# Hybrid encoder trunk on eight cores: band mask multiplied on GpSimd, x and h moved through one paced list, head norm of the mLSTM in six stages, constants loaded between pieces of x

**Trace summary.** One profiled execution on the slowest core, in us unless ns is written; L12 is line 12 of the kernel. 1 busy time (PEld: TensorE's weight loads), 2 busy tenths in 40 slices (PEclk: granted clock), 3 DMA queues, 4 the chain that ended last, 5 costly groups with the idle time before them and its releaser, 6 DMA issues.

```text
span 5989.6 us, 91519 instructions; the slowest of 8 cores (5964.7 to 5989.6 us)
## 1 busy us (share of the span) xinstructions
PE 5614.4 (94%) x28266; PEld 2613.6 (44%) x28832; DVE 2810.3 (47%) x5247; ACT 2154.8 (36%) x4078; POOL 1561.4 (26%) x2136
## 2 busy tenths in 40 slices
PE   6999898977999999999999999999999899999999
PEld 2444343433444444444444444444444444444444
DVE  2524436555445445444444454453545656455232
ACT  2123543435343244333443242442444433223221
POOL 1012303433112243332211233432312333222110
PEclk9999999998999999999999999999999999999999
DMA  5647645455556454456746444554855544576455
GB/s 125 131 78 162 159 69 97 82 122 144 112 113 117 71 90 78 87 108 132 193 98 127 76 84 76 90 109 71 216 118 112 104 79 85 107 170 123 74 92 114
DMA packets 327691, 657.91 MB, mean 110 GB/s; under 512 B 111792, under 2 KB 180016, under 8 KB 321072
## 3 DMA queue, kind: packets, MB, share of 16 engines
q0 software_dynamic: 124992, 398.38, 41.4%
q1 hardware_dynamic: 202224, 253.63, 13.7%
HBM read 925.98 MB, written 124.26 MB: 175 GB/s over the span
## 4 chain that ended last, share of the span: by engine, by line
PE 80%; DVE 6%; DMA 4%; ACT 4%; issue 4%; POOL 1%; SPq 1%; DVEq 0%; ACTq 0%; POOLq 0%
PE ps L194 79%; ACT p2s L208 3%; DMA u_s<-xT 2%; DVE p2s L214 2%; DVE p2s L211 1%; POOL p2s L211 1%; ACT tring L208 1%; SPq L132 1%; DMA p2s<-qr_s 1%; PE ps L198 1%; DMA cf_s<-cf 1%; DVE xT L214 0%; DVE actS L211 0%; DMA p2s<-u_s 0%; ACT L208 0%
## 5 line engine op out<-in xcount | busy, mean ns | idle before, releaser
L194 PE MATMUL ps<-hH,wring 128*128 128x512 bf16 x14312 | 3302.1, 384 | 64.7 <-ACT tring L208 22.6
L194 PEld LDWEIGHTS ps<-hH,wring 128*128 128x128 bf16 x14656 | 1425.8, 99 | 1717.6 <-issue 133.1
L194 PE MATMUL ps<-actS,wring 128*128 128x512 bf16 x7304 | 1672.1, 381 | 25.2 <-DVE actS L211 15.5
L208 ACT ACTIVATE tring<-ps 128x512 f32<-128x512 f32 (+1 forms) x1104 | 653.6, 594 | 1765.8 <-PE ps L194 1667.8
L211 DVE TENSOR_TENSOR actS<-ps,tring 128x512 bf16<-128x512 f32 x685 | 472.7, 691 | 1354.5 <-PE ps L194 967.7
L194 PEld LDWEIGHTS ps<-actS,wring 128*128 128x128 bf16 x7488 | 722.9, 98 | 844.4 <-issue 39.6
L214 DVE SCALAR_TENSOR_TENSOR xT<-ps,xT 128x512 f32<-128x512 f32 x640 | 440.9, 690 | 550.9 <-PE ps L194 539.8
L211 POOL TENSOR_TENSOR nacc<-nacc,nsq 128x512 f32<-128x512 f32 x360 | 430.4, 1196 | 695.4 <-ACT nsq L208 684.2
L211 POOL TENSOR_TENSOR p2s<-p2s 128x520 bf16<-128x520 bf16 (+2 forms) x256 | 314.4, 1231 | 923.0 <-DVE p2s L234 452.4
L208 ACT ACTIVATE p2s<-p2s 128x128 bf16<-128x128 f32 (+1 forms) x672 | 300.8, 448 | 669.5 <-DVE p2s L214 425.7
L214 DVE SCALAR_TENSOR_TENSOR tring<-tring,ps 128x512 f32<-128x512 f32 x275 | 189.0, 688 | 421.4 <-PE ps L194 327.5
(11 more groups left out here) (79 smaller groups left out, 3105.2 us busy)
## 6 DMA issues: line engine op xcount, KB each, us to landing
wring<-wgu POOLq DMA_DIRECT2D x352, 512.0 KB, 5.8
wring<-wd POOLq DMA_DIRECT2D x264, 352.0 KB, 4.7
x_s<-xT SPq DMA_DIRECT2D x64, 512.0 KB, 7.8
xT<-x_s SPq DMA_DIRECT2D x64, 512.0 KB, 16.0
wring<-wga POOLq DMA_DIRECT2D x64, 384.0 KB, 4.9
wring<-wgm POOLq DMA_DIRECT2D x64, 384.0 KB, 5.6
wring<-wo POOLq DMA_DIRECT2D x48, 512.0 KB, 6.6
wring<-wu POOLq DMA_DIRECT2D x32, 512.0 KB, 9.3
```

Of the source, the lines that this page charges most:

```text
L194: return self.op("pe", lambda e: e.matmul(out, lhsT, rhs, start=start, stop=stop), reads=reads, writes=writes, inc=inc)
L208: return self.op("act", lambda e: e.activation(out=out, in_=in_, func=func, **kw), reads=reads, writes=writes)
```

**Timings so far.**

| what | value |
|---|---|
| time, median of 3 | 5999.13 us (5993.56 to 6959.18) |
| profiled execution | 5991.27 us, span 5989.6 us (cores 5964.7 to 5989.6) |
| TensorE (PE) busy | 5614.4 us, 94% |
| VectorE (DVE) busy | 2810.3 us, 47% |
| ScalarE (ACT) busy | 2154.8 us, 36% |
| GpSimd (POOL) busy | 1561.4 us, 26% |
| granted clock of TensorE, cores | 0.977 to 0.979 |
| chain of waits, share of PE | 80% |
| DMA | 657.91 MB, mean 110 GB/s |

**Reference program.**

```python
D_MODEL, BATCH, SEQ, DEPTH = 1024, 16, 2048, 2      # D_FF = 2816
for l in range(DEPTH):
    x = x + 0.5 * swiglu(rms_norm(x, ffn1_norm[l]), ffn1_w_gate[l], ffn1_w_up[l], ffn1_w_down[l])
    h = rms_norm(x, mix_norm[l])
    proj = h @ w_in[l]
    qa, ka, va, qm, km, vm, om, gm, gmerge = jnp.split(proj, split_idx, axis=-1)
    # A: 8 query heads, 2 key heads of 64, QK norm, partial rotary; token i sees |i - j| <= 128,
    #    in blocks of 128 queries against the previous, the own and the next block of keys
    y_a = windowed_gqa_with_sink(qa, ka, va, attn_sink[l])
    # B: 4 heads of 128; conv and silu on q and k; forward and backward scans in chunks of 128
    y_m = bidirectional_mlstm(qm, km, vm, om, gm, mlstm_gate_bias[l], mlstm_out_norm[l])
    #    its end: h = h_fwd + h_bwd; h = (h - mean) * rsqrt(var + eps) per head; times sigmoid(om)
    g_a, g_m = jnp.split(jax.nn.sigmoid(gmerge), 2, axis=-1)
    x = x + (g_a * (y_a @ w_branch_attn[l]) + g_m * (y_m @ w_branch_mlstm[l])) @ w_out[l]
    x = x + 0.5 * swiglu(rms_norm(x, ffn2_norm[l]), ffn2_w_gate[l], ffn2_w_up[l], ffn2_w_down[l])
    x = rms_norm(x, block_out_norm[l])
```

**Patch.**

- Attention: the mask of the previous and the next block was added to the scores in PSUM by a second matmul (identity times a tile of 0 and -30000). It is now a 0/1 mask that GpSimd multiplies into the probabilities after the exponential, in place. Queries and keys are loaded by ranges of 512 tokens, all heads in one DMA.
- x and h: saves, stores and loads go into one list `dq`, in pieces of 512 KB for x (512 KB for h, in halves), from which the main loop takes one at every second dense unit, or at every one when the list holds over 14. `dq_need` empties the list up to a tag.
- Head norm of the mLSTM: its three parts (sum and squares; statistics and normalised tile; transpose) become six, one step apart or two, with buffers of their own, and the last ones of a head are emitted among the steps of the next head.
- Start: the constants are issued between the four pieces of the first x tile, the weights of the first units wait for x, and the first FFN begins with one half of the token tile, whose other half is normed after two units.
- The rate of phase 2 is from 0.92 of the pass's cost less 41 where it was 20; some steps count for 0.8, 1.6, or hold the generator for 6 to 9 us of dense work. The ring of work tiles has 7 slots where it had 8.

```diff
-               ("mprev", 512), ("mnext", 512), ("maskF", 128), ("maskB", 128)):
+               ("maskF", 128), ("maskB", 128)):
...
-        def load_consts():
-            evs = []
-            for key, dst, src in (("cst0", cb, cb_d), ("cst1", par, par_d), ("cst2", cf, cf_d)):
-                evs.append(c.dma("sp", key, dst[:], src[:, :], writes=[Buf(key)]))
-            cstB.writers = evs
+        def load_consts(k):
+            key, dst, src = (("cst0", cb, cb_d), ("cst1", par, par_d), ("cst2", cf, cf_d))[k]
+            cstB.writers.append(c.dma("sp", key, dst[:], src[:, :], writes=[Buf(key)]))
...
-        AHEAD = NW - 2
+        ahead = [NW - 2]
+        wdep = {}
...
+                c.dma("pool", f"w{sl}", wslot[sl][:, 0:n], src, reads=wdep.get(q, ()), writes=[wslotB[sl]])
...
+        dq = []
+
+        def dq_add(tag, f):
+            dq.append((tag, f))
+
+        def dq_step():
+            if dq:
+                dq.pop(0)[1]()
+
+        def dq_need(tag):
+            while any(t == tag for (t, _) in dq):
+                dq_step()
...
+        def load_x(V, s, t5, now=False):
             src = x_d[s, t5].rearrange("p (k t) -> p k t", k=8)
-            for q in range(parts):
-                c.dma("sp", f"lx{V.slot(t5)}_{q}", V.x(t5)[:, q * w:(q + 1) * w], src[:, q * w:(q + 1) * w],
-                      writes=V.xb(t5)[q * w:(q + 1) * w])
+
+            def mk(q):
+                def f():
+                    c.dma("sp", f"lx{V.slot(t5)}_{q}", V.x(t5)[:, 2 * q:2 * q + 2], src[:, 2 * q:2 * q + 2],
+                          writes=V.xb(t5)[2 * q:2 * q + 2])
+                return f
+            for q in range(4):
+                if now:
+                    yield mk(q)()
+                else:
+                    dq_add(("lx", s, t5), mk(q))
+
+        def delayed(n, tags, g):
+            for _ in range(n):
+                yield
+            for tag in tags:
+                dq_need(tag)
+            yield from g
...
+                units = [(jj, sub) for jj in range(HJ) for sub in range(2)]
+                if head is not None and half == 0:
+                    units = [(jj, sub) for sub in range(2) for jj in range(4)] + units[8:]
+                    ahead[0] = NW - 4
+                got = {}
+                for ui, (jj, sub) in enumerate(units):
+                    if jj not in got:
+                        got[jj] = wget(("gu", f, l, half * HJ + jj))
+                    ws, wB = got[jj]
+                    if head is not None and half == 0:
+                        if ui == 2:
+                            head()
+                        if ui == 7:
+                            ahead[0] = NW - 2
...
+        def read_x(V, s, t5):
             z = SC[s]
-            c.dma("sp", f"lx{V.slot(t5)}_{q}", V.x(t5)[:, 2 * q:2 * q + 2], z.x[t5][:, 2 * q:2 * q + 2], reads=[z.xB[t5][q]],
-                  writes=V.xb(t5)[2 * q:2 * q + 2])
+
+            def mk(q):
+                def f():
+                    c.dma("sp", f"lx{V.slot(t5)}_{q}", V.x(t5)[:, 2 * q:2 * q + 2], z.x[t5][:, 2 * q:2 * q + 2], reads=[z.xB[t5][q]],
+                          writes=V.xb(t5)[2 * q:2 * q + 2])
+                return f
+            for q in range(4):
+                dq_add(("lx", s, t5), mk(q))
...
+            if xg[0] is not None:
+                need(xg[0])
+            for tag in xg[1]:
+                dq_need(tag)
             if t == 0:
-                merge_load(V, s, 1)
+                merge_load_h(s, 1, now=True)
+                merge_load_y(V, s, 1)
             else:
                 alias(V.xb(3), yaB + ymB)
-                for q in range(4):
-                    read_x(V, s, 3, q)
-            need(xg)
+                read_x(V, s, 3)
+                dq_need(("lx", s, 3))
...
+        def norm_apply(V, sub, l, fast):
+            j = {}
+            yield from norm_pe(V, sub, j, True) if fast else norm_stats(V, sub, j)
+            for k, f in enumerate(apply_ops(V, sub, "g_ffn1", l, j, hH[sub], hHB[sub])):
+                f()
+                if k % 2:
                     yield
 
-        def prologue0(V, s, l, jobs):
-            first = V is views[0]
+        def prologue0(V, s, l):
+            for _ in range(6):
+                yield
             for sub in range(2):
-                load_x(V, s, sub, 4 if first else 1)
-            if first:
-                load_consts()
-            else:
-                for _ in range(6):
-                    yield
-            for sub in range(2):
-                yield from norm_pe(V, sub, jobs[sub], True) if first else norm_stats(V, sub, jobs[sub])
-                for k, f in enumerate(apply_ops(V, sub, "g_ffn1", l, jobs[sub], hH[sub], hHB[sub])):
-                    f()
-                    if k % 2:
-                        yield
+                yield from norm_apply(V, sub, l, False)
+
+        def first_loads(V, s):
+            for k, _ in enumerate(load_x(V, s, 0, now=True)):
+                if k < 3:
+                    load_consts((0, 1, 2)[k])
+            for _ in load_x(V, s, 1, now=True):
+                pass
+            wdep[0] = V.xb(0)
+            for k in range(1, 6):
+                wdep[k] = V.xb(1)
...
-                    c.mm(bk[kvh][0][:, :], kr[pr, ks], qr[pr, :, qs], start=True, stop=(j == n), reads=[krB] + qrB,
+                    c.mm(bk[kvh][0][:, :], kr[pr, ks], qr[pr, :, qs], start=True, stop=True, reads=[qrB[n // 4], qrB[j // 4]],
                          writes=[bk[kvh][1]])
-                if j != n:
-                    for kvh in range(2):
-                        c.mm(bk[kvh][0][:, :], CBs("ident"), CBs("mprev" if j < n else "mnext"), start=False, stop=True,
-                             reads=[cstB], writes=[bk[kvh][1]])
                 out = []
                 for kvh in range(2):
                     pt, ptB = ptR.next()
                     c.act(pt, bk[kvh][0][:, :], AF.Exp, scale=0.125, reads=[bk[kvh][1]], writes=[ptB])
+                    if j != n:
+                        p4 = pt.rearrange("p (g q) -> p g q", g=4)
+                        c.tt("pool", p4, p4, CBs("maskB" if j < n else "maskF").unsqueeze(1).broadcast_to([128, 4, 128]), ALU.mult,
+                             reads=[cstB], writes=[ptB])
...
+                h4 = hsum.rearrange("p (c e) -> p c e", c=4)
 
                 def epi_b(gi):
-                    g = GO[gi]
-                    h4 = cacc[0].rearrange("p (c e) -> p c e", c=4)
-                    c.tt("dve", cacc[0], cacc[0], cacc[1], ALU.add, reads=[caB[1]], writes=[caB[0]])
-                    c.red(sml[:, 2, 0:4], h4, ALU.add, reads=[caB[0]], writes=[smB])
+                    c.tt("dve", hsum, cacc[0], cacc[1], ALU.add, reads=caB, writes=[hsB])
+                    c.red(sml[:, 2, 0:4], h4, ALU.add, reads=[hsB], writes=[smB])
+
+                def epi_sq(gi):
                     for k in range(4):
-                        c.act(hn[:, k * 128:(k + 1) * 128], h4[:, k], AF.Square, accum_out=sml[:, 3, k:k + 1], reads=[caB[0]],
-                              writes=[hnB, smB])
-
-                def epi_c(gi):
-                    g = GO[gi]
-                    h4 = cacc[0].rearrange("p (c e) -> p c e", c=4)
-                    mu, var, rstd = sml[:, 4, 0:4], sml[:, 5, 0:4], sml[:, 6, 0:4]
+                        c.act(junk, h4[:, k], AF.Square, accum_out=sml[:, 3, k:k + 1], reads=[hsB], writes=[jkB, smB])
+
+                mu, var, rstd, nmr = (sml[:, i_, 0:4] for i_ in (4, 5, 6, 7))
+
+                def epi_c1(gi):
                     c.ts("dve", mu, sml[:, 2, 0:4], 1.0 / 128, None, ALU.mult, reads=[smB], writes=[smB])
                     c.tt("dve", var, mu, mu, ALU.mult, reads=[smB], writes=[smB])
                     c.stt(var, sml[:, 3, 0:4], 1.0 / 128, var, ALU.mult, ALU.subtract, reads=[smB], writes=[smB])
                     c.ts("dve", var, var, float(EPS), None, ALU.add, reads=[smB], writes=[smB])
                     c.tt("pool", rstd, var, nhalf, ALU.pow, reads=[smB, gB], writes=[smB])
-                    c.stt(sml[:, 7, 0:4], mu, -1.0, rstd, ALU.mult, ALU.mult, reads=[smB], writes=[smB])
+
+                def epi_c2(gi):
+                    c.stt(nmr, mu, -1.0, rstd, ALU.mult, ALU.mult, reads=[smB], writes=[smB])
+
+                def epi_id(gi):
                     for k in range(4):
                         c.act(hn[:, k * 128:(k + 1) * 128], h4[:, k], AF.Identity, scale=sml[:, 6, k:k + 1], bias=sml[:, 7, k:k + 1],
-                              reads=[caB[0], smB], writes=[hnB])
-
-                def epi_d(gi):
+                              reads=[hsB, smB], writes=[hnB])
+
+                def epi_d(gi, h=h):
...
+                stages = {4: epi_a, 5: epi_b, 6: epi_sq, 7: epi_c1, 8: epi_c2, 9: epi_id, 11: epi_d}
...
+                for st in range(21):
                     gi, k = st // 5, st % 5
                     if gi < 4 and k < 4:
                         emit_o(gi, k)
                     if k == 1 and gi + 1 < 4:
```

(133 more changed lines are left out.)

68 lines of the change are left out of this document (33 added, 35 removed).

**Outcome.** The edit saved 4.3% of the run time.

The changed kernel takes 5740.69 us (median; 5734.63 to 6042.48) against 5997.18 us: 0.9571 of the time before, 95% interval 0.9549 to 0.9593, 256 us less. The forecast was 5855 us, with 5785 to 5945 as its range.

A forecast was written before the change was run, and what follows sets the result against it. TensorE, busy 94% of the span, was taken as the bound. Mask 53, norm 60, clock 22 and start 20 sum to 155, less some 10 for new waits: 5999 - 145, about 5855 us, 8 in 10 within 5785 to 5945.

The forecast's parts named there:

- The mask costs 53 us of TensorE's time: Attention: 240 mask matmuls leave TensorE at 0.22 us each, 53 us in all, nearly all of it on the path.
- 60 us of the 95 us that the transposes wait come back: mLSTM head norm: transposes wait 95.0 us for ScalarE's normalised tile; with steps between the norm's links, 60 us return.
- The clock gives back 20 to 25 us: TensorE's granted clock: its dips shrink with the waits, giving back 20 to 25 us.
- The start gives 20 of the 38 us: First slice: x before most constants and one norm half before the first matmul save about 20 of 38 us.
- The paced list gives 0 to 10 us: Moves of x and h: spreading 512 KB pieces may return 10 us of waits but delays loads: 0 to 10.
- The strongest way to the other side: GpSimd's weight issues wait for ring slots, delaying masks; paced x arrives late: 6134 us; chance of slower 0.04.

**Why the forecast was right in direction and too small in size.**

The time fell by 256 us, to 0.9571, where 144 were forecast. Each part of the change, undone alone, cost: the mLSTM schedule 161 us, the mask 38 to 44, the paced list of x and h 32, the start 23. Their sum, 254 to 260, is about the whole gain. Each of them is known to 10 to 20 us only, and in the first stretch the old start put back cost 24 us while the whole change had gained 14, so some 10 us in the sum are an effect of parts on one another or noise.

**The main cause is the head norm in six stages.** With its six stages put together into three, and nothing else changed, the kernel took 5881 us: 132 to 140 of the 256 us back. The norm of a group of four chunks is a chain over VectorE (sum), ScalarE (squares), VectorE (statistics), GpSimd (power), VectorE, ScalarE (the normalised tile) and TensorE (transpose). Engines work through their instructions in order, and where two links are emitted in one step, the engine with the second stands until the first is done, and with it all that lies behind it, the silu and the products of the feed-forward pass that TensorE needs. In the kernel before, ScalarE stood 340 us for VectorE's links of this chain, and VectorE 322 for ScalarE's silu in the feed-forward pass; after, 62 and 123; with three stages 378 and 312. The timeline of before shows it: a silu that depended on nothing in the norm, and whose matmuls had ended by 1036.40 us, started at 1047.53, right as the norm's tile was done. (The Trainium skill, "Perfetto Trace Analysis", under "Tensor Engine Instruction", says that ScalarE, VectorE and GpSimd are strict FIFO. This trace agrees.)

Of the 140 us, 101 are idle time of TensorE (294 us against 193) and 39 are busy time: the same 28592 matmuls took 5585 us instead of 5546, at a granted clock of 0.980 to 0.983 instead of 0.988 to 0.991. Of TensorE's two levels, 2.4 and 1.2 GHz, it was granted the lower one for more of the time, and in these traces that goes with the stretches in which it stands: the short pass at the end was at 0.97 with 67 us idle, is at 1.00 with 21, and with three stages was at 0.98 with some 60. So 10 us of stall there came with about 4 more.

Point by point:

- *The mask costs 53 us of TensorE's time, nearly all on the path.* Mostly right: with the mask back on TensorE 38 to 44 us returned. The size of one matmul, taken from a full slice and not from the 379 ns of its record, was sound (a slice of 100 us without idle time holds 465, so 240 take 52 us).
- *60 us of the 95 us that the transposes wait come back, since the norm's links get steps of their own.* This is the step that failed. It took one row of TensorE's waits as the whole price of the norm. Measured, the distance between the norm's links was worth 132 to 140 us, of which 101 idle time. The row even mixes two things: some 40 of the 95 us are transposes of k waiting for the silu after the convolution. And with three stages in the new schedule the row is 20.8 us and the kernel still loses 132 to 140. Much of the chain's cost stood under other names: TensorE for the silu of a gate (56 us with three stages, 19 with six), ScalarE for VectorE, VectorE for ScalarE. The rows of ScalarE's and VectorE's waits would have shown a chain that stalls two engines for over 300 us each; its price they wouldn't have given.
- *The clock gives back 20 to 25 us.* Too small. By the mean of the six cores with complete records the gain splits into 159 us of idle time, 52 of mask matmuls and 43 of clock. That is twice what was forecast, as the stall that went was twice the forecast too (159 against 60 for the transposes and 20 for the start).
- *The start gives 20 of the 38 us.* Right, with a reserve: the old start put back cost 23 us, with the wait for the last constant back at 40.5 us from 12.6, but the stretch to the first projection shortened by only 14 us from the kernel before to the changed one (mean of the eight cores).
- *The paced list gives 0 to 10 us.* Too small: 32. In the stretches from a projection to the next attention the list was worth 16, 11 and 11 us, and 1.5 in the other one. Pieces of 512 KB of h took 14.1 us to land with it and 25.2 without it, pieces of x 11.5 and 17.6. The forecast had named that place and priced it by two rows of waits, not by the 28 us for which TensorE stood in the first projection alone (153.46 us busy of 182.0).
- *The strongest way to the other side, masks late behind GpSimd's weight issues.* It didn't come: TensorE waited 1.2 us in all for GpSimd's tiles in phase 2, though GpSimd went from 26 to 32% busy and its multiplications stood 338 us for the exponentials.
- *The pacing* of attention and mLSTM among the dense units had no term in the forecast. Put back alone it cost 0 to 24 us, 16 against those executions of the kernel before that agree with one another.

What stays open: which of the six divisions matters most, and how the rest of the mLSTM's 161 us (some 20 to 30, known no better than to 20) is shared by the pacing, the separate buffers and the tail that is woven into the next head. With the whole old mLSTM schedule the transposes' wait was 98 us, in the new schedule with three stages 21, so that wait was real, but cheap.

**What to carry to other kernels.**

Where two streams of work are woven into in-order engines, give a chain that crosses engines a step of the other stream between its links. Two links in one step made the engine with the second stand, and the stream behind it paid: here 132 to 140 us of 5881. Look for such a chain in the waits of the engines that carry it (here ScalarE for VectorE, 340 us in the chain, and VectorE for ScalarE, 322), not in the one row of the bottleneck engine that names its last tile. Those waits say that the chain stalls, not what it is worth: ScalarE's 378 us fell to 62 for a gain of 132 to 140, and only the run that undid this one thing gave the size. And a stall of TensorE cost more than its length where the granted clock was lower with it: here 39 us on top of 101.

**What the runs showed of the hardware that I had not expected.**

- The clock's share: 28592 matmuls took 5546 us busy in the changed kernel (granted clock 0.988) and 5585 with the norm in three stages (0.981), with nothing else different.
- A GpSimd multiplication of 128x512 bf16 in place with a mask repeated over four heads took 1195 ns in the mean of 240 (median 1150), about as long as one without the repeat (mean 1199, median 1067 for 520 columns). The Trainium skill, "GPSIMD Engine Reference", under "Elementwise — side-by-side cycle accounting", gives about 2.6 cycles for an element with two inputs; its worked example divides by 1.2 GHz, which would be 1.1 us here as an estimate, and the trace agrees (median 1150 ns).
- The same 512 KB of h took 14.1 us to land where its neighbours were issued one at a time, and 25.2 us where they were issued together. Stores of x of the same size stayed at 10.4 and 10.1 us.
